# Six weight slots and single unit buffers in the expert stage of a one-core decoder step

**Trace summary.** One profiled execution on the slowest core, in us unless ns is written; L12 is line 12 of the kernel. 1 busy time (PEld: TensorE's weight loads), 2 busy tenths in 40 slices (PEclk: granted clock), 3 DMA queues, 4 the chain that ended last, 5 costly groups with the idle time before them and its releaser, 6 DMA issues.

```text
span 1012.2 us, 19351 instructions
## 1 busy us (share of the span) xinstructions
PE 931.9 (92%) x7882; PEld 564.3 (56%) x7882; DVE 500.5 (49%) x1040; ACT 232.7 (23%) x483; POOL 243.5 (24%) x281
## 2 busy tenths in 40 slices
PE   4999999999999997779999999999999898899895
PEld 4878877887788777636834344443343343334332
DVE  2138857885787586985623333332333232323225
ACT  3232125113411341154112111121111111111213
POOL 0039904960694089200100000000000000000000
PEclk9999999999999999989999999999999898999988
DMA  8643044214412507129699999999999999999971
GB/s 244 188 125 93 20 134 130 82 44 127 138 55 65 159 2 272 45 111 421 227 352 408 393 419 419 420 420 419 419 420 418 419 420 420 419 420 420 419 307 44
DMA packets 76741, 265.11 MB, mean 262 GB/s; under 512 B 12942, under 2 KB 44240, under 8 KB 51799
## 3 DMA queue, kind: packets, MB, share of 16 engines
q1 hardware_dynamic: 72791, 254.16, 64.9%
q0 software_dynamic: 3856, 9.64, 2.5%
HBM read 263.81 MB, written 5.89 MB: 266 GB/s over the span
## 4 chain that ended last, share of the span: by engine, by line
PE 63%; DMA 23%; DVE 7%; ACT 3%; SPq 2%; issue 2%; DVEq 0%; ACTq 0%
PE bank L1335 61%; DMA big<-in_w_up 22%; ACT big L1632 2%; SPq L403 2%; DMA big<-in_w_in 1%; PE bank L630 1%; DVE big L1922 1%; ACT L1632 1%; DVE big L1979 1%; DVE big L1975 0%; DVE big L899 0%; DVE big L1170 0%; SPq L1230 0%; PE bank L695 0%; DVE big L1985 0%
## 5 line engine op out<-in xcount | busy, mean ns | idle before, releaser
L1335 PE MATMUL bank<-big 64*64 64x64 f32 (+8 forms) x7412 | 872.5, 374 | 58.0 <-DMA big<-in_w_up 23.9
L1335 PEld LDWEIGHTS bank<-big 64*64 64x64 f32 (+4 forms) x7412 | 508.6, 143 | 404.1 <-issue 333.3
L1632 ACT ACTIVATE big<-bank 128x512 f32<-128x512 f32 (+8 forms) x283 | 121.7, 459 | 617.7 <-PE bank L1335 471.3
L1176 POOL DMA_INDIRECT big<-xg,big x26 | 25.9, 995 | 502.6 <-PE bank L630 398.1
L2121 POOL TENSOR_SCALAR big<-big 128x256 f32<-128x256 f32 x120 | 127.1, 1060 | 0.4
L1047 DVE TENSOR_TENSOR big<-big,bank 128x256 f32<-128x256 f32 x26 | 11.0, 422 | 207.9 <-ACT big L1632 207.9
L2133 POOL TENSOR_TENSOR big<-big 128x256 f32<-128x256 f32 x120 | 87.3, 727 | 0.3
L1085 DVE TENSOR_TENSOR big<-big,bank 128x512 f32<-128x512 f32 x104 | 71.5, 688 | 12.7 <-PE bank L1335 11.4
L1922 DVE SCALAR_TENSOR_TENSOR big<-big 128x256 f32<-128x256 f32 x120 | 73.8, 615 | 4.1
L992 DVE TENSOR_SCALAR big<-bank 128x1 uint32<-128x1 f32 x26 | 4.0, 156 | 112.8 <-PE bank L1335 112.5
L1632 ACT ACTIVATE big<-big 128x272 f32<-128x272 f32 (+9 forms) x108 | 49.9, 505 | 41.3 <-DVE big L1857 11.3
(11 more groups left out here) (156 smaller groups left out, 356.8 us busy)
## 6 DMA issues: line engine op xcount, KB each, us to landing
big<-in_w_gate SPq DMA_DIRECT2D x64, 1024.0 KB, 20.0
big<-in_w_up SPq DMA_DIRECT2D x64, 1024.0 KB, 23.1
big<-in_w_down SPq DMA_DIRECT2D x64, 1024.0 KB, 24.8
big<-in_w_in SPq DMA_DIRECT2D x29, 1024.0 KB, 5.4
big<-in_w_out SPq DMA_DIRECT2D x2, 2048.0 KB, 12.3
big<-in_state_wkv SPq DMA_DIRECT2D x32, 64.0 KB, 2.3
out_wkv_s<-big SPq DMA_DIRECT2D x32, 64.0 KB, 3.8
big<-in_x_prompt SPq DMA_DIRECT2D x2, 512.0 KB, 3.9
```

Of the source, the lines that this page charges most:

```text
L1176: pool.indirect_dma_start(out=x[0:n, :], out_offset=None, in_=xg, in_offset=bass.IndirectOffsetOnAxis(ap=idxu[0:n, col:col + 1], axis=0), ...
L1335: return nc.tensor.matmul(out_, lhsT=lhsT, rhs=rhs, start=start, stop=stop)
L1632: return nc.scalar.activation(out_, in_, f, **kw)
```

**Starting point.**

| | us |
|---|---|
| median of three runs | 1014.0 (1013.97 to 1015.3) |
| the profiled execution | 1014.02 |
| its span | 1012.2 |
| TensorE busy | 931.9 (92%) |
| VectorE / ScalarE / GpSimd busy | 500.5 / 232.7 / 243.5 |

**Reference program.**

```
h = silu(einsum('td,edf->tef', x, w_gate)) * einsum('td,edf->tef', x, w_up)
routed = einsum('tef,efd->td', h * gate, w_down)         # 64 experts, 1024 x 256
shared = (silu(x @ ws_gate) * (x @ ws_up)) @ ws_down     # every row
y = rmsnorm(h_in + routed + shared)
```

**Modification.**

- NSLOT becomes 6. Slot 5 first holds the shared expert, all three matrices (wsd becomes its w_down part); its first routed expert is 5, loaded after the shared work. Slots get an order in memory of their own (SLOT_AT), and experts 3 and 4 are loaded in full before the routing is known, as the memory of earlier stages comes free.
- The room for the sixth slot comes from single copies of xeT, hid and hT, two of GT in place of six, and shared memory for ye, xq, OHg and others.
- ws_down is issued third in the queue. normf_g goes to the end of the early loads.
- TensorE does the first unit earlier: ten of the 32 k-steps of the shared gate-up come behind gate_up(0), and turn(0) is moved ahead. VectorE makes the first index list before it orders the experts.
- shared_down is done in units 0 and 1, in four pieces of 512 columns and one for the sample rows, in a bank of its own, and the adds on VectorE follow.
- ScalarE does a Sqrt of one column ahead of the tail, before it waits for the last sums.

```diff
-        NSLOT = 5
-        SHARED_SLOT = 3
-        NXE, NYE, NIX, NGT = 2, 2, 8, 6
+        NSLOT = 6
+        SHARED_SLOT = 5
+        SLOT_AT = (1, 2, 3, 5, 0, 4)
+        NXE, NYE, NIX, NGT = 2, 2, 8, 2
...
-        xeT = [E.take(KT, 2 * SLOTS) for _ in range(2)]
-        hid = [E.take(FE) for _ in range(2)]
-        hT = [E.take(2, 2 * SLOTS) for _ in range(2)]
+        xeT, hid, hT = E.take(KT, 2 * SLOTS), E.take(FE), E.take(2, 2 * SLOTS)
...
+            sp.dma_start(wsd, A['ws_down'][0].rearrange("(j p) d -> p j d", p=128)).then_inc(S['wsd_in'], 16)
             for e in range(3):
                 for part in range(3):
                     load_item(sp, part, e, expert_w(part, e))
+            sp.wait_ge(S['h2_ready'], 8)
+            load_item(sp, 0, 3, expert_w(0, 3))
+            sp.wait_ge(S['x2_ready'], 3)
+            sp.dma_start(xg[0:NP, :].rearrange("(t p) d -> p t d", p=128), x2p[:, 0:2, :]).then_inc(S['x2_out'], 16)
+            sp.dma_start(xg[NP:NT, :], x2p[0:NS, 2, :]).then_inc(S['x2_out'], 16)
+            load_item(sp, 1, 3, expert_w(1, 3))
+            sp.wait_ge(S['wo_mm'], 3)
+            for part in range(2):
+                load_item(sp, part, 4, expert_w(part, 4))
+            sp.wait_ge(S['mk_ready'], 1)
             load_item(sp, 2, 3, expert_w(2, 3))
...
-            sp.wait_ge(S['shg_mm'], 4)
-            load_item(sp, 0, 3, expert_w(0, 3))
-            load_item(sp, 1, 3, expert_w(1, 3))
             sp.wait_ge(S['perm_out'], 1)
...
+                if u == 0:
+                    sp.wait_ge(S['shg_mm'], 4)
+                    for part in range(2):
+                        load_item(sp, part, SHARED_SLOT, expert_w(part, SHARED_SLOT))
                 if after:
                     sp.wait_ge(S['yx_mm'], u + 1)
...
+                if u == 1:
+                    sp.wait_ge(S['shd_mm'], NDOWN)
+                    load_item(sp, 2, SHARED_SLOT, expert_w(2, SHARED_SLOT))
...
             shared_gate_up(0, 0)
-            shared_gate_up(0, 1, 0, 2)
             pe.wait_ge(S['mk_ready'], 1)
...
-            shared_gate_up(0, 1, 2, 4)
+            shared_gate_up(0, 1, 0, 5)
...
             permute()
-            shared_gate_up(1, 0)
+            shared_gate_up(1, 0, 0, 4)
+            turn(0)
             index(2)
-            turn(0)
-            shared_gate_up(1, 1)
+            shared_gate_up(1, 0, 4, 6)
             pe.wait_ge(S['perm_out'], 1)
...
                 gate_up(q)
-                if q:
-                    combine(q - 1)
+                if q == 0:
+                    shared_gate_up(1, 0, 6, KT)
+                    shared_gate_up(1, 1)
+                    turn(1)
+                    shared_down(0)
+                    turn_gates(0)
+                    turn_hidden(0)
+                    down(0)
+                    shared_down(1)
+                    continue
+                if q == 1:
+                    shared_down(2)
+                combine(q - 1)
                 turn_hidden(q)
                 turn_gates(q)
                 if q + 1 < NU_E:
                     turn(q + 1)
                 down(q)
+                if q == 1:
+                    shared_down(3)
+                    shared_down(4)
...
+            fn(stat[:, 15:16], stat[:, 15:16], ACT.Sqrt)
             act.wait_ge(S['cb_sum'], NC * LAST + 1)
...
             onehot(0)
+            count_keys()
+            fetch_rows(0)
             order_experts()
             onehot(1)
```

More of the change, by code:

```diff
@@ L331, in layer_step @@
         shs = big[:, hs0:hs0 + D]
-        scm = E.take(9 * NE)
+        scm = E.take(15 * NE)
         sc, rp, MK = (scm[:, 3 * NE * i:3 * NE * i + 3 * NE].rearrange("p (t e) -> p t e", t=3) for i in range(3))
         PGT = scm[:, 0:NT]
-        bi, bm = (E.take(3, NE) for _ in range(2))
+        bi, bm = (scm[:, 3 * NE * i:3 * NE * i + 3 * NE].rearrange("p (t e) -> p t e", t=3) for i in (3, 4))
         keyr, below = bi[:, 0, :], bi[:, 1, :]
@@ L349, in layer_step @@
         OH = [E.take(3, 2 * SLOTS) for _ in range(2)]
-        OHg = E.take(3, 2 * SLOTS)
+        OHg = scm[:, 9 * NE:15 * NE].rearrange("p (t n) -> p t n", t=3)
         code = m8.rearrange("p a b -> p (a b)").rearrange("p (t e) -> p t e", t=3)
@@ L355, in layer_step @@
         rowl = E.take(3, 8).bitcast(U32)
-        xeT = [E.take(KT, 2 * SLOTS) for _ in range(2)]
-        hid = [E.take(FE) for _ in range(2)]
-        hT = [E.take(2, 2 * SLOTS) for _ in range(2)]
+        xeT, hid, hT = E.take(KT, 2 * SLOTS), E.take(FE), E.take(2, 2 * SLOTS)
         idxu = E.take(NIX).bitcast(U32)
         xe = [x2p[:, i, :] for i in range(NXE)]
[L361 to L365, removed]
+        x2T_flat = x2T.rearrange("p k n -> p (k n)")
+        GT = [x2T_flat[:, NT * i:NT * i + NT] for i in range(NGT)]
+        ye = [x2p[:, 2, :], x2T_flat[:, NGT * NT:NGT * NT + D]]
+        xq = x2T_flat[:, NGT * NT + D:NGT * NT + D + QD]
+        E8 = xeT.rearrange("p k n -> p (k n)")[:, 0:8 * NE].rearrange("p (a e) -> p a e", a=8)
         comb_q = ps[0][:, 128:128 + QD]
@@ L375, in layer_step @@
         ps_rt, ps_pos, ps_pgt, ps_perm = ps[0], ps[1], ps[2], ps[3]
[L376 to L381, removed]
+        ps_sh, ps_sd, ps_ss = (ps[4], ps[5], ps[6], ps[7]), ps[4][:, :], ps[5][:, 256:512]
+        xe1, ye1, oh1 = xe[0], ye[NU_E % 2], OH[0][:, :, 0:SLOTS]
+        xeT1 = xeT.rearrange("p k n -> p (k n)")[:, 0:KT * SLOTS].rearrange("p (k n) -> p k n", k=KT)
+        hid1 = hid[:, 0:2 * SLOTS]
+        hT1 = hT.rearrange("p j n -> p (j n)")[:, 0:2 * SLOTS].rearrange("p (j n) -> p j n", j=2)
         for n in """wgu_in wd_in""".split():
@@ L644, in gate_up @@
                         ins = mm(bank[lo:lo + w, :].rearrange("p (a f) -> p a f", a=2),
-                                 xeT[q % 2][:, k, lo:lo + w], slot_w[n % NSLOT][0][:, :, k, :],
+                                 xeT[:, k, lo:lo + w], slot_w[n % NSLOT][0][:, :, k, :],
                                  k == 0, k == KT - 1)
@@ L711, in combine @@
                     else:
+                        if n == 2 and q < 2:
+                            pe.wait_ge(S['shy_ready'], (3, 4)[q])
                         ins = mm(comb_bank(q, n), GT[q % NGT][:, 128 * t:128 * t + r],
@@ L808, in turned @@
                     if h == 0:
-                        wait(act, 'h_mm', q - 1)
-                    note(fn(xeT[q % 2][:, 4 * h:4 * h + 4, :].rearrange("p k n -> p (k n)"), ps_x[h][:, :], ACT.Copy),
+                        wait(act, 'h_mm', q)
+                    note(fn(xeT[:, 4 * h:4 * h + 4, :].rearrange("p k n -> p (k n)"), ps_x[h][:, :], ACT.Copy),
                          'xet_ready')
@@ L814, in sigma @@
                 act.wait_ge(S['h_mm'], q + 1)
-                wait(act, 'htr_mm', q - 1)
-                note(fn(hid[q % 2], ps_gu[q % 2][:, 0:FE], ACT.Sigmoid), 'sig_ready')
+                wait(act, 'htr_mm', q)
+                note(fn(hid, ps_gu[q % 2][:, 0:FE], ACT.Sigmoid), 'sig_ready')
             def hidden_turned(q):
                 act.wait_ge(S['htr_mm'], q + 1)
-                wait(act, 'yx_mm', q - 1)
-                note(fn(hT[q % 2].rearrange("p j n -> p (j n)"), ps_ht[:, 0:FE], ACT.Copy), 'ht_ready')
+                wait(act, 'yx_mm', q)
+                note(fn(hT.rearrange("p j n -> p (j n)"), ps_ht[:, 0:FE], ACT.Copy), 'ht_ready')
             def store(q):
@@ L1055, in pair @@
                 gates(q)
-                if DOWN_AT <= q < DOWN_AT + NDOWN:
-                    shared_rows(q - DOWN_AT)
-                hidden(q)
-                if q:
-                    add_late(q - 1)
+                if q == 1:
+                    shared_rows(1)
+                if q == 2:
+                    shared_rows(3)
+                    shared_rows(4)
+                hidden(q)
+                if q == 0:
+                    shared_hidden(1)
+                    v.memset(xq, 0.0)
+                    shared_rows(0)
+                    take_gates(0)
+                    return
+                if q == 1:
+                    shared_rows(2)
+                add_late(q - 1)
                 take_gates(q)
```

74 lines of the change are left out of this document (32 added, 42 removed).

**Outcome.** About level: a run takes 0.34% more time than it did.

The median of the runs of the changed kernel is 1018.0 us (1017.07 to 1019.69, five runs) against 1014.0 us (1013.8 to 1015.3) for the kernel before, a ratio of 1.0034 [1.0022, 1.0046]: slower, by more than the 0.2% that a measurement can tell from no change. The forecast was 1015.9 us with a range of 1010.5 to 1019.5. The time lies in the range, on the side of the slower cases; "same" was given the highest chance and did not come. The move from before is 4.0 us where 1.9 was forecast.

The account below looks back on a forecast made before the run. The prediction took the load queue up to w_up(61), then 49.8 us of TensorE, to bound the kernel. Loads -2.5, start +3.9, holes +0.8 and root table -0.3 gave +1.9 on 1014.02: 1015.9 us, range 1010.5 to 1019.5.

Parts of the forecast that it names:

- What bounds the kernel: Whole kernel: the load queue's start, holes and bytes up to w_up(61), then 49.8 us of TensorE, set the end.
- A faster TensorE unit is worth nothing: Expert units: TensorE has over 20 us in hand, while an earlier or fuller queue is worth its whole gain.
- Loads left: Expert loads up to w_up(61): 169 count in place of 170, one load saved, -2.5 us.
- Start of the refills: First refill waits for unit 0, through at 509.55; against 505.68 the queue starts 3.87 us later, +3.9 us.
- rival B: First gather lands late beside the longer early loads, moving unit 0 by 3.7 us: 1019.6 us; chance 0.14.
- Unknown costs: First gather's landing, taken at nothing (3.7 us if it takes 8.3), and units 0 and 1, held to 1 us each.
- Holes: Queue from first refill to unit 3: idle 5.8 us, 7.45 with the start, where 6.6 was lost before; +0.8 us.
- Single buffers, w_down(5): Single xeT, hid, hT and two GT cost nothing; w_down(5), issued after the last shared_down, costs nothing.
- Root table: Tail: an early Sqrt removes the 1.28 us table load, but VectorE idled only 0.32 us for it; -0.3 us.
- A, the holes close: Rival, units 0 to 3: the queue's 5.8 us of idle time go, 1010.1 us; chance 0.18.
- C, no early first unit: Rival: TensorE waits for another step, unit 0 ends at 513.4 after all; B's price, within B's chance 0.14.
- Halfway: Final time: the range of 8 in 10, 1010.5 to 1019.5, said to reach halfway to A's end and B's.

Follow-up runs that it names:

- a_warm: Changed kernel with two k-steps of the shared gate-up put back ahead of the wait for the mask; 1021.2 us, 1.006.
- b_down0: Kernel before with its nine pieces of shared_down in units 0 to 8 in place of 4 to 12; 1019.07 us, 1.0036.
- a_all_ahead: Changed kernel with the whole shared gate-up ahead of gate_up(0); 1021.88 us, 1.0068.
- a_defer: Changed kernel with the last 2.5 MiB of early loads held back until the first gather has landed; 1017.67 us, 1.003.
- a_order: Changed kernel with w_down of expert 59 issued behind gate and up of 60 to 62, w_down of 62 behind those of 63; 1015.21 us, 1.0004.
- a_best: Changed kernel with a_warm, a_defer and a_order together; 1012.94 us, 0.9984.
- v1: a_best with shared_down back in units 4 to 12, ws_down in a place of its own, w_down(5) loaded early, normf_g late; 1006.28 us, 0.9911.

**Why the prediction was right, and where not.**

**What bounds the kernel** was right: in every run the wait for w_up(61) and 47.8 to 49.8 us behind it make the end. In the kernel before, the changed one, a_warm, b_down0, a_all_ahead and a_defer it is the last wait for w_up; in a_order, a_best and v1 one of 1.04 to 1.06 us for w_up(63) follows 17.4 us later, about the seven loads of 2.50 us that lie between. "A faster TensorE unit is worth nothing" is right only behind the first units: in them b_down0's four pieces of shared_down cost their full length. Read together, the profiles give a shorter form of the sum. From unit 3's refill on the queue is full, so the wait for w_up(61) ends later by as much as that refill comes later, less 2.50 us for each load fewer that stands between the two. Against before (562.76, 962.39), from the issue times and the waits of each profile:

| kernel | refill of unit 3 | loads fewer | sum | end of the wait for w_up(61), measured |
|---|---|---|---|---|
| changed | +9.50 | 2 | +4.50 | +4.44 |
| a_warm | +15.11 | 2 | +10.11 | +10.13 |
| a_all_ahead | +10.30 | 2 | +5.30 | +5.42 |
| a_order | +9.38 | 3 | +1.88 | +1.76 |
| a_defer | +9.38 | 2 | +4.38 | +4.53 |
| a_best | +7.48 | 3 | -0.02 | +0.08 |
| b_down0 | +5.32 | 0 | +5.32 | +5.54 |

(Two fewer, not one: before, unit 3's refill has 33 expert loads ahead of it and 9 behind w_up(61), after it has 36 and 8.) The forecast had the same content in two terms, start and holes; this one needs only the time at which the queue stays full, and shows the price of the change at once: what stands on TensorE ahead of that point counts, shared_down above all (from the first refill to unit 3's it is 61.14 us in a_best and 52.57 in v1, without it). For v1 the sum fails: refill +1.11, three loads fewer, -6.39 for a measured -4.76. Its queue had not run empty when unit 3's refill came: 20.5 MiB issued from the first refill on take 51.3 us, and three gathers by the forecast's estimate 2.4, together more than the 52.57 us that there were.

**Loads left, -2.5:** right, a_order measured 2.56 to 2.68 for one.

**Start of the refills, +3.9:** the step that failed. "So unit 0 is through at 513.36 - 4.5 + 0.9 - 0.2 = 509.55"; it was 511.12. The subtraction itself is right, as a_best shows with 509.10. Two things stood in it at nothing. One I had not thought of: moving two k-steps away from the mask opens 0.40 us of idle time, and in two of the four profiles with that list the clock fell there, for some 1.6 us. The other is rival B, under "Unknown costs": "I take nothing". The gather did wait behind the longer early queue: it took 6.6 to 6.9 us to land where TensorE came early (a_all_ahead, a_order, a_warm), 3.4 to 3.6 with the queue held back (a_best, a_defer). That is B's mechanism at a lower price, 2.0 to 2.2 us of waiting rather than 3.7. In the changed kernel's own profile it is hidden behind the slower clock (TensorE's weight loads waited 0.4 us). The forecast held against B that "the backlog is under 4 us then"; the gather's landing at 499.6 to 501.2 in all four runs with the early queue, whether it was issued at 493.1 or 495.7, shows that this backlog, which moved until 498 to 500, sets it; with the backlog held back it landed at 497.3 (a_best, issued at 493.90). The Trainium skill (DMA: Bandwidth & Descriptors, Queues, rings and completion order) has the engines take turns between queues packet by packet. The traces agree only for the backlog's end: in a_order the gather's queue moved 9 packets from 495 to 497 and 214 from 497 to 499, beside 67 of the weights, and the gather, issued at 493.55, landed in 6.7 us all the same. Why it began so late is open.

**Holes, +0.8:** 0.5 us short in the length of the units (61.14 from the first to the fourth refill for 60.7). With 1.57 from the start and 0.2 elsewhere that makes the whole difference between +2.2 and +4.44. Which part of the two long units is short of its measure stays open.

**Single buffers, w_down(5):** nothing, as forecast; from 500 to 966 TensorE waits in the changed kernel only for w_up and, 0.5 us, for the bare copy in unit 0 that the forecast counted, and a_best's refills fall where the sum without them puts them.

**Root table, -0.3:** right, 0.28 measured. The Trainium skill's rule (ScalarE: Activation LUTs, What ACT_TABLE_LOAD costs) would have given up to 2.66. The trace agrees on the load, 1.28 us, but shows no drain on either side of it, and only what VectorE waited for came back. The span behind the wait for w_up(61) shrank by 1.3 us (49.8 to 48.47); the rest, 1.0, is TensorE's: unit 24's first stretch took 12.84 us for 13.79. Its clock was below 1.00 in both, from 961 to 968 before, behind a wait of 4.70 us, and from 967 to 971 after, behind one of 3.47. No term held that microsecond. It is luck, and it hid half of the miss: at the wait for w_up(61) the forecast is 2.2 us short, at the end of the span 1.2. No run tried the table load by itself.

**Rivals.** A, the holes close, did not come. B came in a smaller form. C, no early first unit, falls by a_all_ahead. The chances were less sound than the sum: a centre of 1015.9 against an edge of 1016.0 parts the forecast's own 0.68 in about equal halves, not 0.44 and 0.24, and with B's 0.14 "slower" would have had the highest chance. "Halfway" to A's end and to B's is 1011.5 and 1019.3; 1018.0 lies within that as well, and within the forecast's own range.

What stays open: why runs of one kernel differ by this much. The account covers the profiled execution of the changed kernel, 1017.07 us, the shortest of its five; that the longer ones, up to 1019.69, had a wait or a clock of that kind is not shown. In a_warm and a_all_ahead the runs fall into two groups. Of the upper group only a_warm's profile was taken, and in it a gather wait is followed by 8 us at half clock; that the other runs of the group had the same is argued. a_defer, without the wait, had no such runs in six. Nor does a run have the sixth slot by itself, or the kernel before with a_order's two loads put back, so that how much of v1's 0.9% is the slot's is not known.

**What to carry to other kernels.**

Where a queue of loads bounds the kernel, find the moment from which it never runs empty again. Work on the engine that frees its buffers (here TensorE) counted in full ahead of that moment, and next to nothing behind it while the engine still waited for loads there; so put deferrable work (here shared_down) behind it, and count the loads ahead of each one that is waited for at the end, since putting one of them behind it paid 2.7 us here. A buffer more gained nothing here while its room was paid for with work moved ahead of that moment: the kernel with the sixth slot was 0.3% slower with that work in front, and 0.9% faster with it moved back, the first unit repaired and two loads put back.

**What the hardware showed that I had not expected.**

The clock can fall behind two waits of under a microsecond each, and not every time. With idle times of 0.83 and 0.40 to 0.45 us and sixteen k-steps between them, the granted clock fell in two profiles (0.50 from 490 to 492 in the changed kernel, 0.55 in a_defer) and stayed at 1.00 in two others with the same list up to there (a_order, a_all_ahead); with the second gap filled by two k-steps it stayed in all five (before, a_warm, a_best, v1, b_down0). Two of four against none of five makes the gap the likely cause and does not prove it. After waits of 2.0 us for the gather it stayed in a_order and a_all_ahead and stood at 0.50 for some 8 us in a_warm after 2.18. What it cost is in the same rows: the 46 instructions behind the mask took 7.52 us in the changed kernel and 7.56 in a_defer, 5.88 in a_order and a_all_ahead.
